# First mixer: the sum of a group's squares by elementwise adds and two rounded products with ones

### What is the reference?

```python
def rms_norm(x, w):
    xf = x.astype(jnp.float32)
    return xf * lax.rsqrt(jnp.mean(xf * xf, axis=-1, keepdims=True) + RMS_EPS) * w.astype(jnp.float32)
...
    y = y.reshape(bsz, seq, SSD_D_INNER) * jax.nn.silu(z.astype(jnp.float32))
    y = rms_norm(y.reshape(bsz, seq, g_, SSD_D_INNER // g_), norm_w.reshape(g_, SSD_D_INNER // g_))
    y = y.reshape(bsz, seq, SSD_D_INNER).astype(u.dtype)
    return y @ w_out
```

### What does the change do?

The function y_sq has two rounded products in place of three fp32 ones. The four squares of a group are added elementwise into one tile, the first add on GpSimd, the second and third on VectorE; ScalarE copies the sum into a rounded high part (ys_hi), VectorE subtracts to get the low part (ys_lo), and one product of ones with each part gives the sum over channels. The gating of the fourth tile goes from GpSimd to VectorE. TensorE's place for the products is now eleven steps into the group's fills, where before it was straight behind the heads, then after four and after eight steps. At the end of the last group the first of two evictions stands before the third add, the rest behind the low part. The column ones_c is broadcast to a 128 x 128 matrix of ones as the stationary operand.

```diff
--- before.py
+++ after.py
@@ -240,6 +240,8 @@
         ident = ident_tri[:, CA_IDENT:CA_IDENT + P]
         tri = ident_tri[:, CA_TRI:CA_TRI + P]
         ones = ident_tri[:, CA_ONES:CA_ONES + P]
+        ones_c = sb("ones_c", [P, 1], F32R)
+        ones_r = ones_c[:].broadcast_to([P, P])
         b_hi = sb("b_hi", [P, KD, L2], F32R)
         b_lo = sb("b_lo", [P, KD, L2], F32R)
         wff = sb("wff", [P, KD, 8])
@@ -263,6 +265,9 @@
         dcol = small[:, 320:336]
         d32 = sb("d32", [P, HEADS])
         cst = sb("cst", [P, T], F32R)
+        over_rs0 = ExitStack()
+        ys_hi = sb("ys_hi", [P, T], F32R, over_rs0)
+        over_rs0.close()
         rs0 = sb("rs0", [P, L2])
         carried = sb("carried", [P, 8])
         pick = sb("pick", [4 * HEADS, HEADS], F32R)
@@ -279,6 +284,10 @@
         bt = sb("bt", [P, T], F32, ssd)
         ct2 = [sb(f"ct{i}", [P, T], F32, ssd) for i in range(2)]
         xdt = sb("xdt", [P, NCH, T], F32, ssd)
+        over_xdtd = ExitStack()
+        sb("under_ys_lo", [P, T], F32, over_xdtd)
+        ys_lo = sb("ys_lo", [P, T], F32R, over_xdtd)
+        over_xdtd.close()
         xdtd = sb("xdtd", [P, 2, T], F32, ssd)
         btok = sb("btok", [P, NCH, P], F32, ssd)
         csp = sb("csp", [P, NCH, HEADS], F32, ssd)
@@ -2055,7 +2064,7 @@
                     b_at.add()
 
             def y_sum(g):
-                pool.wait_ge(ysq_ready, g * 4 + 2)
+                pool.wait_ge(ysq_ready, g * 5 + 2)
                 nc.gpsimd.tensor_tensor(xdtd[:, 0], xdtd[:, 0], xdtd[:, 1], ALU.add).then_inc(ysum_ready, 1)
 
             def decayed_c(g, r):
@@ -2065,9 +2074,8 @@
 
             for g in range(GROUPS):
                 if g:
-                    gated(g - 1, 3)
                     ssd_lo(g - 1)
-                    pool.wait_ge(yvar_done, g * 3)
+                    pool.wait_ge(yvar_done, g)
                 for i in range(2):
                     ssd_cuts("a", g, i)
                 pool.wait_ge(da_ready, 2)
@@ -2098,7 +2106,6 @@
                     ssd_cuts("b", g, r)
                     if r == 6 and g < GROUPS - 1:
                         y_sum(g)
-            gated(GROUPS - 1, 3)
             ssd_cuts("end", 0)
             ssd_lo(GROUPS - 1)
             ssd_cuts("end", 1)
@@ -2340,6 +2347,7 @@
             pub.add(KD)
 
             act.wait_ge(s_ident, 16)
+            nc.scalar.activation(ones_c[:], ones[:, 0:1], ACT.Copy).then_inc(pick_ready, 1)
             for i in range(4):
                 rows = slice(HEADS * i, HEADS * (i + 1))
                 nc.scalar.activation(pick[rows, :], ident[rows, rows], ACT.Copy).then_inc(pick_ready, 1)
@@ -2387,16 +2395,17 @@
 
                 act.wait_ge(y_ready, g * 4 + (j + 1))
                 act.wait_ge(st_done, g * 3 + 3)
-                if j == 2:
-                    act.wait_ge(ysum_ready, g + 1)
-                elif j == 3:
-                    act.wait_ge(yvar_done, g * 3 + 1)
-                slot = j if j < 2 else 3 - j
-                nc.scalar.activation(xdtd[:, slot], xs2[g % 2][:, j], ACT.Square).then_inc(ysq_ready, 1)
+                if j >= 2:
+                    act.wait_ge(ysum_ready, g * 4 + j - 1)
+                nc.scalar.activation(xdtd[:, min(j, 1)], xs2[g % 2][:, j], ACT.Square).then_inc(ysq_ready, 1)
+                if j == 3:
+                    act.wait_ge(ysum_ready, g * 4 + 3)
+                    act.wait_ge(yvar_done, g)
+                    nc.scalar.activation(ys_hi[:], xdtd[:, 0], ACT.Copy).then_inc(ysq_ready, 1)
 
             def y_rstd(g):
 
-                act.wait_ge(yvar_done, g * 3 + 3)
+                act.wait_ge(yvar_done, g + 1)
                 own.did(nc.scalar.activation(eh[0], bank[2], ACT.Ln, scale=1.0 / 512, bias=lneps[:, 0:1]))
                 own.wait()
                 nc.scalar.activation(bank[2], eh[0], ACT.Exp, scale=-0.5).then_inc(yrstd_ready, 1)
@@ -2776,6 +2785,24 @@
                                                scalar=dcol[:, g * 4 + j:g * 4 + j + 1],
                                                in1=bank[6 + j % 2], op0=ALU.mult, op1=ALU.add).then_inc(yv_ready, 1)
 
+            def y_gated(g):
+
+                dve.wait_ge(y_ready, g * 4 + 3)
+                dve.wait_ge(yv_ready, g * 4 + 4)
+                nc.vector.tensor_tensor(xs2[g % 2][:, 3], xs2[g % 2][:, 3], zt[:, 3], ALU.mult).then_inc(y_ready, 1)
+
+            def square_summed(g, j):
+
+                dve.wait_ge(ysq_ready, g * 5 + j + 1)
+                dve.wait_ge(ysum_ready, g * 4 + j - 1)
+                nc.vector.tensor_tensor(xdtd[:, 0], xdtd[:, 0], xdtd[:, 1], ALU.add).then_inc(ysum_ready, 1)
+
+            def square_low(g):
+
+                dve.wait_ge(ysq_ready, g * 5 + 5)
+                dve.wait_ge(ysum_ready, g * 4 + 3)
+                nc.vector.tensor_tensor(ys_lo[:], xdtd[:, 0], ys_hi[:].bitcast(F32), ALU.subtract).then_inc(ysum_ready, 1)
+
             def y_norm(g, then=None):
 
                 dve.wait_ge(yrstd_ready, g + 1)
@@ -2791,7 +2818,10 @@
             for g in range(GROUPS):
                 if g:
                     y_tile(g - 1, 3)
+                    y_gated(g - 1)
                     convolved(g, 5, bank[SSD_TILES.index(("c", g, 5)) % 2])
+                    square_summed(g - 1, 3)
+                    square_low(g - 1)
                     y_norm(g - 1)
                 for c in range(NCH):
                     dve.wait_ge(xtok_done, g * 4 + (c + 1))
@@ -2833,8 +2863,13 @@
                     ssd_evict("b", g, r, keep=("c", 5))
                     if r + 2 < HPG:
                         decay(g, r + 2)
+                square_summed(g, 2)
             y_tile(GROUPS - 1, 3)
-            ssd_evict("end", 0)
+            y_gated(GROUPS - 1)
+            ssd_evict("end", 0, which=slice(0, 1))
+            square_summed(GROUPS - 1, 3)
+            square_low(GROUPS - 1)
+            ssd_evict("end", 0, which=slice(1, None))
             assert len(SSD_PLAN["end", 1][1]) == 4
             y_norm(GROUPS - 1, lambda j: ssd_evict("end", 1, which=slice(0, 1)) if j == 1 else None)
             ssd_evict("end", 1, which=slice(1, None))
@@ -3204,7 +3239,7 @@
             for _ in range(4):
                 next(ssd_stream)
             pe.wait_ge(dts_ready, 1)
-            pe.wait_ge(pick_ready, 6)
+            pe.wait_ge(pick_ready, 7)
             for c in range(NCH):
                 last = nc.tensor.matmul(bank[4][:, c * HEADS:(c + 1) * HEADS], dts[:, c * P:(c + 1) * P],
                                         pick[:].bitcast(F32), start=True, stop=True)
@@ -3217,23 +3252,22 @@
             nc.tensor.matmul(bank[5][:, 0:P], ones, small[:, 128:256], start=True, stop=True).then_inc(cs_mm, 1)
             pour("in", 3)
 
-            def y_sq(g, j):
-                if j == 1:
-                    pe.wait_ge(ysum_ready, g + 1)
-                    pe.wait_ge(yn_ready, 4 * g)
-                else:
-                    pe.wait_ge(ysq_ready, g * 4 + (j + 1))
-                nc.tensor.matmul(bank[2], ones, xdtd[:, 1 if j == 2 else 0], start=(j == 1), stop=(j == 3)).then_inc(yvar_done, 1)
+            def y_sq(g):
+                pe.wait_ge(ysum_ready, g * 4 + 4)
+                pe.wait_ge(yn_ready, 4 * g)
+                nc.tensor.matmul(bank[2], ones_r, ys_hi[:], start=True, stop=False)
+                nc.tensor.matmul(bank[2], ones_r, ys_lo[:], start=False, stop=True).then_inc(yvar_done, 1)
 
             def group(g):
                 xs, ct = xs2[g % 2], ct2[g % 2]
                 pour("a", g, 0)
+                pour("a", g, 1)
+                for _ in range(3):
+                    next(ssd_stream)
                 if g:
-                    y_sq(g - 1, 2)
-                pour("a", g, 1)
-                if g:
-                    y_sq(g - 1, 3)
-                pour("a", g, 2)
+                    y_sq(g - 1)
+                for _ in range(SSD_PLAN["a", g, 2][0] - 3):
+                    next(ssd_stream)
                 if g:
                     pe.wait_ge(dm_ready, g * 8)
                     pe.wait_ge(eh_ready, g * 8)
@@ -3319,15 +3353,12 @@
                                                      eh[r % 3][:, cols], start=False, stop=True) for r in heads]
                     last[0].then_inc(y_mm, 1)
                     last[1].then_inc(y_mm, 1)
-                    if j == 3:
-                        y_sq(g, 1)
 
             for g in range(GROUPS):
                 group(g)
                 b_at.add(4)
             pour("end", 0)
-            y_sq(GROUPS - 1, 2)
-            y_sq(GROUPS - 1, 3)
+            y_sq(GROUPS - 1)
             pour("end", 1)
             for _ in range(13):
                 next(ssd_stream)
```

### What did one profiled run look like?

How to read it: one execution, slowest core, us unless ns; L and a number is a source line. 1 busy time by engine, 2 the same in 40 slices (tenths; PEclk the granted TensorE clock), 3 DMA queues, 4 the chain that set the end, 5 groups by cost and what they waited for, 6 DMA issues and landing times.

```text
span 2282.2 us, 31346 instructions
## 1 busy us (share of the span) xinstructions
PE 2233.9 (98%) x12303; PEld 1824.5 (80%) x12303; DVE 928.5 (41%) x1521; ACT 878.1 (38%) x1253; POOL 1220.8 (53%) x1058
## 2 busy tenths in 40 slices
PE   8999999999999999999999999999999999999998
PEld 6777777788888777777778888877888889889897
DVE  5556554611111632666551111157554236414233
ACT  4343343624224454555362423435333224222223
POOL 3665666645454465888765444445313245555555
PEclk9999999999999999999999999999999999999999
DMA  5222212232222222211232233222311113333232
GB/s 158 74 63 86 74 62 85 77 102 92 92 92 93 92 89 68 66 56 56 66 103 92 92 97 104 90 95 71 100 48 38 56 56 93 93 93 93 92 97 79
DMA packets 236567, 189.68 MB, mean 83 GB/s; under 512 B 9295, under 2 KB 225804, under 8 KB 236316
## 3 DMA queue, kind: packets, MB, share of 16 engines
q1 hardware_dynamic: 234190, 183.78, 26.2%
q10 hardware_dynamic: 2254, 4.18, 0.6%
HBM read 185.83 MB, written 2.10 MB: 82 GB/s over the span
## 4 chain that ended last, share of the span: by engine, by line
PE 88%; POOL 4%; DVE 3%; ACT 3%; issue 2%; DMA 0%; SPq 0%; DVEq 0%; ACTq 0%; POOLq 0%
PE ps L2908 44%; PE ps L3181 12%; PE ps L1470 8%; PE ps L679 4%; PE ps L3047 3%; PE ps L2950 3%; PE ps L2960 2%; POOL hdd L460 2%; POOL hdd L458 2%; PE ps L1821 1%; PE ps L1571 1%; POOL w_lo L1976 1%; PE ps L747 1%; PE ps L3314 1%; DVE xc L2593 1%
## 5 line engine op out<-in xcount | busy, mean ns | idle before, releaser
L1976 POOL TENSOR_TENSOR w_lo<-raw,w_hi 128x512 fp32r<-128x512 f32 (+2 forms) x756 | 909.5, 1236 | 907.6 <-ACT w_hi L2154 891.2
L2154 ACT ACTIVATE w_hi<-raw 128x2048 fp32r<-128x2048 f32 (+2 forms) x187 | 324.7, 1737 | 525.4 <-PE ps L2908 348.6
L2908 PE MATMUL ps<-b_hi,w_hi 128*128 128x512 f32 (+1 forms) x1080 | 360.9, 360 | 2.0 <-POOL w_lo L1976 2.0
L2908 PE MATMUL ps<-b_hi,w_lo 128*128 128x512 f32 (+1 forms) x1080 | 361.8, 360 | 0.0
L2908 PE MATMUL ps<-b_lo,w_hi 128*128 128x512 f32 (+1 forms) x1080 | 360.3, 359 | 0.0
L2908 PEld LDWEIGHTS ps<-b_hi,w_hi 128*128 128x128 f32 x1080 | 193.0, 188 | 36.8 <-POOL w_lo L1976 2.5
L2908 PEld LDWEIGHTS ps<-b_hi,w_lo 128*128 128x128 f32 x1080 | 191.7, 188 | 32.3 <-issue 0.5
L2908 PEld LDWEIGHTS ps<-b_lo,w_hi 128*128 128x128 f32 x1080 | 192.0, 188 | 31.6
L2908 PE MATMUL ps<-a_hi,w_lo 128*128 128x512 f32 x512 | 202.5, 396 | 0.0
L2908 PE MATMUL ps<-a_lo,w_hi 128*128 128x512 f32 x512 | 201.3, 393 | 0.0
L2908 PE MATMUL ps<-a_hi,w_hi 128*128 128x512 f32 x512 | 201.1, 393 | 0.0
(11 more groups left out here) (436 smaller groups left out, 4295.6 us busy)
## 6 DMA issues: line engine op xcount, KB each, us to landing
raw<-in_mlp_w_dram SPq DMA_DIRECT2D x128, 512.0 KB, 4.3
raw<-in_w_up_dram SPq DMA_DIRECT2D x44, 512.0 KB, 5.0
raw<-in_ssd_w_in_dram SPq DMA_DIRECT2D x40, 512.0 KB, 4.8
raw<-in_hgrn_w_in_dram SPq DMA_DIRECT2D x48, 256.0 KB, 3.2
raw<-in_w_in_dram SPq DMA_DIRECT2D x24, 512.0 KB, 5.2
raw<-in_w_down_dram SPq DMA_DIRECT2D x20, 512.0 KB, 3.9
raw<-in_ssd_w_out_dram SPq DMA_DIRECT2D x16, 512.0 KB, 4.2
raw<-in_ple_w_gate_dram SPq DMA_DIRECT2D x12, 512.0 KB, 4.0
```

The source lines that it names most:

```text
L1976: last = nc.gpsimd.tensor_tensor(w_lo[:, slot, piece], raw[:, slot, i * q:(i + 1) * q], w_hi[:, slot, piece].bitcast(F32), ALU.subtract)
L2154: nc.scalar.activation(w_hi[:, slot, at:at + n], raw[:, slot, 0:n], ACT.Copy).then_inc(whi_ready, 1)
L2908: last = nc.tensor.matmul(ps[:, b + s, 0:nn], w[:, k, m * P:(m + 1) * P], v[:, k, c0 + s * nn:c0 + (s + 1) * nn], start=(k == 0 and first) ...
```

### What were the times without the change?

| | |
|---|---|
| time, median of 3 | 2285.61 us (2283.25 to 2287.12) |
| time of the profiled execution | 2283.97 us |
| span of the profiled execution | 2282.2 us |
| granted TensorE clock, mean | 0.998 |
| TensorE matmul busy | 2233.9 us (98%) |
| VectorE / ScalarE / GpSimd busy | 928.5 / 878.1 / 1220.8 us |

### What was expected?

TensorE was taken to set the time in the first mixer, with silus behind the statistic limiting inner boundaries. Terms 3 x 0.6 + 1.5 = 3.3 us gave 2282.4 us, range 2278.0 to 2285.8.

### What happened to the run time?

The kernel needs nearly the same time, 0.23% more.

The changed kernel takes 2290.92 us (median of 13 runs, 2287.98 to 2292.74), the kernel before 2285.77 us (13 runs beside them). The ratio is 1.0023 with a 95% interval of 1.0016 to 1.0031: 5.2 us slower. I had forecast 2282.4 us and a range that ends at 2285.8.

A forecast was written before the change was run, and what follows sets the result against it.

The forecast's parts named there:

- a sum over the mixer alone: First mixer: 3 x 0.6 us at the inner boundaries plus 1.5 at the last group, 3.3 us gained in all.
- The term of 0.6 us at each inner boundary: Three inner boundaries of the first mixer: products end 0.4 us earlier; with the slack, 0.6 us kept at each.
- 0.75 us for each new VectorE step: Statistic's chain in the first mixer: 0.75 us per new VectorE step, 0.6 for ScalarE, ending near 219.5 to 220.
- 0.3 us of slack: Inner boundary, before: silu activations ended at 225.93, transposes began at 226.24, so only 0.3 us of slack.
- The wait that I named: Transposes at inner boundaries: some 1.7 us of TensorE's saving becomes a wait for the four silus on ScalarE.
- The term of 1.5 us at the last group: Last group: b_lo, 5.06 us on GpSimd, stands close before its products; an earlier chunk start lets perhaps 1.5 us through.
- The way to slower that I named: Every boundary: serial chain over two engines ends 1 us or more later than added up, statistic later; 2287.5 us.
- The rival in which all 9 us that TensorE saves are kept: First mixer's boundaries: silus do not bind and the 9 us are kept; 2276.5 us, no separate chance given.

### Why was the prediction wrong?

The forecast was a gain of 3.3 us (2282.4 us, at most 2285.8); the kernel became 5.2 us slower. The main cause of the slowdown is where the new column lies. It is 4 bytes wide, takes 32, and pushes the operands that TensorE streams past the loaded weights, the moving operands (a_hi, a_lo, b_hi, b_lo), from multiples of 64 bytes to odd multiples of 32. The kernel before with nothing but an unused column in that place took 2290.74 us against 2285.01 (ratio 1.0025, 1.0015 to 1.0036); the changed kernel took 2290.92 against 2285.77. The whole change with the column placed where it moves nothing took 2285.56 against 2285.01 (1.0000, 0.9991 to 1.0009).

**The step that failed: a sum over the mixer alone.** I added up what the engines do where one of the mixer's four groups ends (three inner boundaries at 0.6 us, the end of the last group at 1.5), and took the other 1,900 us as unchanged because no instruction there is. The diff's line with the declaration stood in front of me, and I gave it no price. Its price is larger than all the rest: TensorE's stream in the second MLP needs 267.67 us for products that took 266.85 before, 0.31% more.

**How much of the loss is pace.** In the kernel with the column alone, the offset of the same instructions to the kernel before grows steadily by 0.45 us over the mixer, 0.99 and 0.97 over the two MLPs, 0.15 over the second mixer and 0.74 over the last feed-forward part (331.18 us from the first to the last product of its stream, 330.44 before): about 3.3 us, of 5.7 in the medians. Two jumps in the same profile, of 1.1 us behind 1530 us and 1.6 behind 1770, lie in stretches with a lower granted clock (0.94 against 0.97 before, and 0.97 against 1.00). The profile of before is of an execution with a high clock (0.998), so such a pair shows more of this than the average. Over all runs the mean clock was 0.9960 with the column alone and 0.9971 in the kernel before; if TensorE would otherwise have run at full clock, that is worth 0.0011 x 2288, about 2.5 us, an estimate. Runs of equal clock give a second reading: at a recorded 0.996 the column alone took 2290.74 us (median of six) and the kernel before 2286.53 (of seven), 4.2 us apart. So pace is 3 to 4 us of the loss; the rest goes with the lower clock, which no run isolates. The lower clock does not need the move: the change with nothing moved had 0.9962 as well, and that can hold back up to about 2 us (0.0009 x 2285, an estimate), against 0.95 us that its mixer saves. At a recorded 0.996 it took 2285.72 us (median of ten), 0.8 us less than the kernel before. Why these programs are granted less stays open.

**Which tensors.** With the working tiles alone moved by 32 bytes the kernel took 2286.69 us (1.0004, 0.9995 to 1.0013) and kept its pace. With the moving operands moved by 32 and the tiles by 64 it took 2291.87 (1.0023, 1.0014 to 1.0033), and the stretch of the MLP 267.85 us. With everything moved by 64 it took 2286.41 (1.0005, 0.9996 to 1.0014).

**The term of 0.6 us at each inner boundary was mis-sized.** I had said that the statistic (the sum of squares and its reciprocal root) would come 0.4 us earlier, with 0.75 us for each new VectorE step, and had added 0.3 us of slack that TensorE had at the next group's transposes (which makes 0.7; I wrote 0.6). Without the move of the tensors the three inner boundaries lost 0.09 us each. From y's last tile to the Ln, ScalarE's first step behind the sum, the changed kernel takes 8.61 us, the kernel before 8.48. The gating took 1.33 us and the add 1.22, since GpSimd was cutting weights meanwhile (its own 5.03 us became 5.50); the low part, with GpSimd idle, took 0.69. On this the Trainium skill, page "SBUF — State Buffer", section "Who interferes with whom", says that a VectorE instruction with two inputs in SBUF contends with a GpSimd instruction that reads SBUF. The trace agrees: the same add took 1.22 us at the second boundary and 0.69 at the last group, where GpSimd was idle.

**The wait that I named was there, and a second one stood behind it.** I had said that TensorE's saved time becomes a wait at the transposes, for ScalarE's silus. It did wait there, and behind the transposes 0.63 us were kept, as forecast. But further on, the third product that builds the next group's state reads a tile from GpSimd (the decayed inputs, xdtd). Already before the change it started 0.05 us behind that tile, and the chain to the tile, too, starts from the statistic, which came 0.13 us later. From y's last tile to this product passed 28.99 us before and 29.09 after, so the 0.63 us were given back in a wait that the prediction did not have.

**The term of 1.5 us at the last group was right in kind and a little large.** Without the move of the tensors the end gained 1.21 us, and the mixer as a whole 0.95. With the change the Ln of the last group comes 7.37 us behind the start of y's last tile, where it was 8.46.

**The way to slower that I named was not the one.** I had given 2287.5 us for a statistic that comes 1 us or more late at every boundary. It came 0.13 late, and the kernel was slower all the same, for another reason. The rival in which all 9 us that TensorE saves are kept was wrong as well: the mixer became 0.95 us shorter.

### What carries over to other kernels?

Read the declarations of a diff like its instructions: a new tensor ahead of others moves them all, and in a kernel that TensorE bounds, 0.3% of pace over the whole program outweighs a saving at four places. Declare small tensors behind the large ones. Padding them to 64 bytes kept the pace of the MLPs here, but not of the last feed-forward part (331.13 us where it was 330.44). And when a stage that a change does not touch runs slower, compare addresses first, with a kernel that holds nothing but the padding. A leaner TensorE gains nothing at a boundary that ends with a wait for a chain over other engines: follow that chain to the last instruction that waits for it.

### What did the runs show of the hardware?

- In this kernel, moving operands of TensorE that begin at odd multiples of 32 bytes stream slower than at multiples of 64; the weights did not move. Rounded products of 128x512 in the MLP, three a step, took 266.85 us in one stretch at multiples of 64 and 267.67 to 267.85 at odd multiples of 32, with a granted clock of 1.00 in each.
- Place within 64 bytes is not all: after the move by 64 the last feed-forward part still slowed down. From the first to the last product of its stream it took 331.13 us against 330.44 before (331.17 after the change); a step of the 128x512 products with b_hi and b_lo there took 699.3 ns against 695.1, by the mean distances between starts (699.6 after the change). No run tells why.
- The working tiles of VectorE, ScalarE and GpSimd can lie at odd multiples of 32 without a loss that these runs resolve (1.0004, 0.9995 to 1.0013).
- A VectorE add of two 128x512 SBUF tiles took 0.69 us with GpSimd idle (at 371.43 us of the changed kernel), 1.22 where GpSimd worked beside it for about half of the time (217.08 us), and 1.42 beside a GpSimd at work throughout (366.77 us).
